# Recurrence over 64-row chunks: state product taken directly, without growth factors; GpSimd's and ScalarE's work beside it re-ordered

**Profile.** The page is one execution under the profiler, slowest core; times in us unless marked ns, Lnnn a source line. Parts: engine busy times, 40 slices in busy tenths (PEclk is TensorE's granted clock), DMA queues, the critical chain, the costliest instruction groups (busy, mean ns, idle before and its releaser), DMA issues.

```text
span 526.7 us, 9659 instructions; the slowest of 8 cores (520.3 to 526.7 us)
## 1 busy us (share of the span) xinstructions
PE 478.7 (91%) x4098; PEld 350.7 (67%) x4098; DVE 326.5 (62%) x505; ACT 289.1 (55%) x403; POOL 78.4 (15%) x60
## 2 busy tenths in 40 slices
PE   0999999698999989899696999989988999999995
PEld 0558777576777746578654787878873467777773
DVE  2997768687677499794214243434444859877842
ACT  4946854819498575534114455545525458666631
POOL 1012232222020000001003124323450000000000
PEclk9999999898999989999768899999998999999999
DMA  8911111031155592016991122394029999999701
GB/s 203 284 41 40 42 40 40 1 70 41 22 99 161 156 271 45 1 74 131 212 300 49 71 93 80 111 296 159 3 85 301 309 358 324 327 337 338 257 0 40
DMA packets 35533, 76.53 MB, mean 145 GB/s; under 512 B 26497, under 2 KB 26497, under 8 KB 31329
## 3 DMA queue, kind: packets, MB, share of 16 engines
q1 hardware_dynamic: 35490, 75.92, 48.1%
HBM read 71.33 MB, written 3.67 MB: 142 GB/s over the span
## 4 chain that ended last, share of the span: by engine, by line
PE 56%; DVE 20%; ACT 12%; issue 7%; DMA 4%; SPq 1%; POOL 0%; DVEq 0%; ACTq 0%
PE bank L1903 9%; PE bank L1881 5%; PE bank L1748 4%; PE bank L1351 4%; PE bank L1886 3%; PE bank L1684 3%; PE bank L1849 3%; PE bank L1627 2%; PE bank L1702 2%; PE bank L1699 2%; DVE xs L424 2%; DVE xprod L422 2%; DMA xT<-in_xT 2%; PE bank L1668 2%; PE bank L1713 1%
## 5 line engine op out<-in xcount | busy, mean ns | idle before, releaser
L1351 PE MATMUL bank<-u_hi,w_hi 128*128 128x512 f32 x160 | 67.7, 423 | 12.4 <-DVE u_lo L963 12.4
L1274 DVE TENSOR_TENSOR ff_lo<-ff,ff_hi 128x1024 fp32r<-128x1024 f32 x56 | 64.9, 1220 | 13.8 <-ACT ff_hi L889 13.8
L889 ACT ACTIVATE ff_hi<-ff 128x1024 fp32r<-128x1024 f32 x56 | 54.7, 1048 | 22.1 <-PE bank L1903 16.2
L1351 PE MATMUL bank<-u_hi,w_lo 128*128 128x512 f32 x160 | 65.6, 410 | 0.0
L1351 PE MATMUL bank<-u_lo,w_hi 128*128 128x512 f32 x160 | 65.5, 409 | 0.0
L1351 PEld LDWEIGHTS bank<-u_hi,w_hi 128*128 128x128 f32 x160 | 31.8, 199 | 25.8 <-issue 18.7
L578 POOL TENSOR_TENSOR wgate_lo<-wgate,wgate_hi 128x512 fp32r<-128x512 f32 x24 | 33.7, 1432 | 81.9 <-ACT wgate_hi L815 81.9
L1351 PEld LDWEIGHTS bank<-u_lo,w_hi 128*128 128x128 f32 x160 | 31.6, 198 | 7.6
L1351 PEld LDWEIGHTS bank<-u_hi,w_lo 128*128 128x128 f32 x160 | 31.6, 197 | 7.4 <-issue 0.5
L1209 DVE TENSOR_TENSOR grow<-bank,cst 64x256 f32<-64x256 f32 x30 | 12.7, 422 | 22.7 <-PE bank L1702 22.5
L560 POOL CAST w_hi<-w_raw 128x1024 fp32r<-128x1024 f32 x8 | 10.5, 1312 | 109.0 <-DMA w_raw<-in_w_z 109.0
(11 more groups left out here) (319 smaller groups left out, 1064.9 us busy)
## 6 DMA issues: line engine op xcount, KB each, us to landing
ff<-in_w_ff_up SPq DMA_DIRECT2D x8, 2048.0 KB, 13.4
ff<-in_w_ff_down SPq DMA_DIRECT2D x8, 2048.0 KB, 14.4
wgate<-in_w_gate SPq DMA_DIRECT2D x8, 1024.0 KB, 6.7
w_raw<-in_w_z SPq DMA_DIRECT2D x10, 512.0 KB, 3.9
xT<-in_xT SPq DMA_DIRECT2D x8, 512.0 KB, 11.0
wout<-in_w_out SPq DMA_DIRECT2D x2, 2048.0 KB, 17.8
own_slot<-in_w_own SPq DMA_DIRECT2D x3, 1024.0 KB, 5.7
wo_mla<-in_w_o_mla SPq DMA_DIRECT2D x1, 2048.0 KB, 13.6
```

Of the source, the lines that this page charges most:

```text
L889: nc.scalar.activation(ff_hi[n % FF_HIS][:, piece], ff[n % FF_SLOTS][:, piece], ACT.Copy).then_inc(s_wh, 1)
L1274: nc.vector.tensor_tensor(ff_lo[n % FF_SLOTS][:, piece], ff[n % FF_SLOTS][:, piece], ff_hi[n % FF_HIS][:, piece].bitcast(F32), ALU.subtrac ...
L1351: ins = mm(ps[2 * b + g], st[b][:, k, :], mv[:, k, t], start=(k == 0 and m == 0), stop=(k == KD - 1 and m == 2))
```

**Starting point.**

| | before |
|---|---|
| median of 3 runs | 527.7 us (526.54 to 531.21) |
| span of the profiled execution, slowest core (core 1) | 526.7 us |
| spans of the 8 cores | 520.3 to 526.7 us |
| TensorE (PE) matmul busy, whole span | 478.7 us (91%) |
| VectorE (DVE), ScalarE (ACT), GpSimd (POOL) busy | 326.5, 289.1, 78.4 us |
| stretch 329 to 341 us (one step of the recurrence), busy | PE 12.00, DVE 5.03, ACT 6.94, POOL 3.61 of 12.00 us; granted clock 1.00 |
| stretch 430 to 460 us (feed-forward), busy | PE 30.00, DVE 26.23, ACT 23.11 of 30.00 us; DMA share 1.00, 327 GB/s |

**Computes.**

```
def step(state, inp):                       # rwkv7_scan
    r_t, w_t, k_t, v_t, a_t, b_t = inp
    sa = einsum('bhvk,bhk->bhv', state, a_t)
    state = (state * w_t[:, :, None, :] + sa[..., None] * b_t[:, :, None, :]
             + v_t[..., None] * k_t[:, :, None, :])
    y_t = einsum('bhvk,bhk->bhv', state, r_t)
    return state, y_t
...
merged = sigmoid(gate_a) * y_a + sigmoid(gate_b) * y_b      # gate_a, gate_b: 1024 -> 1024 projections
h = h + merged @ w_out
f = rms_norm(h, norm_ffn) @ w_ff_up
h = h + square(relu(f)) @ w_ff_down
return rms_norm(h, norm_final)
```

**Patch.** The growth factor and its products, the transposed a and the last w and u are gone. For each chunk n TensorE multiplies the scaled a (`avs`, made by GpSimd) with the state into the bank that holds the product of the masked k-a block and v (`a_state`), VectorE takes the sum out (`s1`), one product applies the inverse (`inverse_product`), ScalarE and VectorE take out u, one product over 128 rows adds both the kv and the bu sums (`kv_and_bu`), and VectorE adds the faded state. The order of the inverses in memory goes by head and chunk, `lak_v` goes over all four quadrants of the array, gate blocks have three slots, the gate's matmuls are placed in four steps between the others, and the loads of the feed-forward weights wait for other events.

```diff
-GATE_SLOTS = 2
+GATE_SLOTS = 3
...
-        def system(c, hd, i):
-            return (c * 2 + hd) * NT + i
+        def system(c, i, m):
+            return (c * 2 + m) * NT + i
...
+        LAK_BANKS, U_BANKS, Y_BANKS = (6, 5), (7, 0), (3, 2)
...
-                sp.wait_ge(s_um, 1)
-                load_ff(0)
-                sp.wait_ge(s_um, 2)
-                load_ff(2)
-                sp.wait_ge(s_gh, 2 * GATES)
-                load_ff(1)
-                sp.wait_ge(s_ue, 1)
+                sp.wait_ge(s_gh, G_PIECES * 6)
                 sp.dma_start(xown[:], a["x_own"]).then_inc(s_late, 16)
                 sp.dma_start(nfin[:], a["norm_final"].partition_broadcast(P)).then_inc(s_late, 16)
+                sp.wait_ge(s_tk, 2 * NT)
+                sp.wait_ge(s_as, NT)
+                load_ff(0)
+                sp.wait_ge(s_xp, NC)
+                load_ff(2)
+                sp.wait_ge(s_gh, 2 * GATES * G_PIECES)
+                load_ff(1)
...
+                def scale_a(i):
+                    if i >= 2:
+                        pool.wait_ge(s_ap, 2 * i - 3)
+                    first = 0 if i else 1
+                    nc.gpsimd.tensor_tensor(avs[:, i % 2].rearrange("p c (m t) -> p c m t", t=CH)[:, :, first:2, :],
+                                            av[:, i, 0].rearrange("p c (m t) -> p c m t", t=CH)[:, :, first:2, :],
+                                            lam[:, :, 2 * i - 1 + first:2 * i + 1].unsqueeze(3).to_broadcast([P, RC, 2 - first, CH]),
+                                            ALU.mult).then_inc(s_as, 1)
+                pool.wait_ge(s_ab, RC)
+                pool.wait_ge(s_sc, NH)
+                scale_a(0)
+                scale_a(1)
                 for n in range(2 * GATES):
+                    for k in range(G_DVE, G_PIECES):
                         pool.wait_ge(s_wh, NZ + 1 + G_PIECES * n + k + 1)
                         nc.gpsimd.tensor_tensor(wgate_lo[n % GATE_SLOTS][:, k, :], wgate[n % GATE_SLOTS][:, k, :], wgate_hi[k][:].bitcast(F32),
                                                 ALU.subtract).then_inc(s_flp, 1)
+                    if n + 2 < NT:
+                        scale_a(n + 2)
...
+                    evac_u(2 * i)
                     if i + 1 < NT:
                         natural_v(i + 1)
+                        round_gate(i + 1, 0)
+                        natural_kb(i + 1, 0)
+                        round_gate(i + 1, 1)
+                    evac_u(2 * i + 1)
                     if i + 1 < NT:
+                        natural_kb(i + 1, 1)
+                        round_gate(i + 1, 2)
+                        round_gate(i + 1, 3)
+                        if i % 2:
+                            gate(i // 2)
...
+                def evac_s1(n):
+                    dve.wait_ge(s_ap, n) if n else dve.wait_ge(s_lv, 1)
+                    nc.vector.tensor_copy(s1[:, n % 2], s1_bank(n).rearrange("p (c v) -> p c v", v=RH)).then_inc(s_s1, 1)
+                def evac_u(n):
+                    i, m = n // 2, n % 2
+                    dve.wait_ge(s_xp, n + 1)
+                    nc.vector.tensor_copy(u_of(i, m, 0), u_bank(n, 0).rearrange("p (c v) -> p c v", v=RH)).then_inc(s_ud, 1)
                 def update(n):
+                    dve.wait_ge(s_tp, n + 1)
+                    total = total_bank.rearrange("p (c v) -> p c v", v=RH)
+                    if n:
+                        dve.wait_ge(s_fd, n)
+                        nc.vector.tensor_tensor(state[:, n % 2], total, faded[:, n % 2], ALU.add).then_inc(s_sd, 1)
+                    else:
+                        nc.vector.tensor_copy(state[:, 0], total).then_inc(s_sd, 1)
+                def fade(n):
+                    dve.wait_ge(s_sd, n + 1)
+                    if n < NC - 2:
+                        nc.vector.tensor_tensor(faded[:, (n + 1) % 2], state[:, n % 2], lam[:, :, n:n + 1].to_broadcast([P, RC, RH]),
+                                                ALU.mult).then_inc(s_fd, 1)
...
+                for i in range(NT):
+                    evac_s1(2 * i)
+                    if i == NT - 1:
+                        mask_r(0)
+                    evac_u(2 * i)
+                    mask_lak(i + 1, 0) if i + 1 < NT else mask_r(1)
                     update(2 * i)
+                    fade(2 * i)
+                    evac_s1(2 * i + 1)
+                    if i + 1 < NT:
+                        mask_lak(i + 1, 1)
+                    evac_u(2 * i + 1)
+                    if i + 1 < NT:
+                        lo_gate(i + 1, 0)
+                        update(2 * i + 1)
+                        fade(2 * i + 1)
...
+                    for c in range(RC):
+                        for e, m in QUADS:
+                            hd = 2 * c + e
+                            ins = mm(s1_bank(2 * i + m)[head(e), c * RH:(c + 1) * RH], lak[own(m), i % 2, hd, :],
+                                     vu[own(m), i % 2, m, hd * RH:(hd + 1) * RH], start=(c == 0), stop=(i == 0 and m == 0), skip_group_check=True)
+                    ins.then_inc(s_lv, 1)
+                def a_state(n):
                     i, m = n // 2, n % 2
+                    pe.wait_ge(s_as, i + 1)
+                    pe.wait_ge(s_lv, i + 1)
                     pe.wait_ge(s_sd, n)
                     for c in range(RC):
+                        for e in range(2):
+                            ins = mm(s1_bank(n)[head(e), c * RH:(c + 1) * RH], avs[head(e), i % 2, c, own(m)], state[head(e), (n - 1) % 2, c, :],
+                                     start=False, stop=True, skip_group_check=True)
+                    ins.then_inc(s_ap, 1)
+                def inverse_product(n):
+                    i, m = n // 2, n % 2
+                    if n == 0:
+                        pe.wait_ge(s_x11l, 32)
+                    pe.wait_ge(s_s1, n + 1)
+                    for c in range(RC):
+                        for e in range(2):
+                            ins = mm(u_bank(n, e)[:, c * RH:(c + 1) * RH], xall[head(e), system(c, i, m), :], s1[head(e), n % 2, c, :],
+                                     start=True, stop=True)
+                    ins.then_inc(s_xp, 1)
+                def kv_and_bu(n):
+                    i, m = n // 2, n % 2
+                    pe.wait_ge(s_nk, 2 * i + 2)
+                    pe.wait_ge(s_ua, n + 1)
+                    pe.wait_ge(s_ud, n + 1)
+                    for c in range(RC):
+                        for e in range(2):
+                            hd = 2 * c + e
+                            ins = mm(total_bank[head(e), c * RH:(c + 1) * RH], kbn[:, i % 2, c, m, head(e)], vu[:, i % 2, m, hd * RH:(hd + 1) * RH],
+                                     start=True, stop=True)
+                    ins.then_inc(s_tp, 1)
...
-                natural_a(0)
                 natural_kb(0, 0)
+                natural_kb(0, 1)
                 lak_v(0)
-                gate_quarter(0, 0)
-                natural_kb(0, 1)
-                pq_products(0)
-                natural_v(1)
                 for i in range(NT - 1):
-                    if (i, 1) not in GATES_AFTER:
-                        gate_quarter(i, 1)
-                    growth(2 * i)
-                    natural_a(i + 1)
-                    growth(2 * i + 1)
+                    if i:
+                        a_state(2 * i)
                     lak_products(i + 1)
+                    inverse_product(2 * i)
+                    gate_step(i, 0)
+                    natural_v(i + 1)
+                    kv_and_bu(2 * i)
+                    gate_step(i, 1)
+                    a_state(2 * i + 1)
                     natural_kb(i + 1, 0)
-                    state_product(2 * i)
+                    gate_step(i, 2)
+                    inverse_product(2 * i + 1)
+                    natural_kb(i + 1, 1)
+                    gate_step(i, 3)
+                    kv_and_bu(2 * i + 1)
                     lak_v(i + 1)
-                    if (i + 1, 0) not in GATES_AFTER:
-                        gate_quarter(i + 1, 0)
-                    natural_kb(i + 1, 1)
-                    state_product(2 * i + 1)
-                    pq_products(i + 1)
-                    if i + 2 < NT:
-                        natural_v(i + 2)
+                a_state(NC - 2)
                 r_products(0)
-                growth(NC - 2)
                 r_products(1)
-                state_product(NC - 2)
-                pe.wait_ge(s_pqa, NT)
-                for m in range(2):
-                    pe.wait_ge(s_sb, m + 1)
-                    for c in range(RC):
-                        ins = mm(ps[0][own(m), c * P:(c + 1) * P], av[:, NT - 1, 0, c, own(m)], sbd[:, m, c, :], start=True, stop=True)
-                ins.then_inc(s_um, 1)
-                gate_quarter(NT - 1, 0)
-                pe.wait_ge(s_ue, 1)
-                for e in range(NH):
-                    for m in range(2):
```

(160 more changed lines are left out.)

165 lines of the change are left out of this document (64 added, 101 removed).

**Forecast.** The prediction took the kernel as bound by TensorE's program order where the change acts. Its sum was 527.7 - 20 (loop work) + 2 (new stalls) - 5 (tail) - 1 (head) = 503.7, given as 503 us, range 494 to 514.

**After the run.** The edit saved 3.7% of the run time.

The changed kernel takes 509.44 us in the median of four runs (the lowest 508.32 us), against 528.0 us before. One of the four, 546.92 us, fell in the chip's slower state and is left out of the ratio: 0.9634, 95% interval 0.9586 to 0.9682, about 19 us faster. The prediction was 503 us, range 494 to 514.

What follows compares the result with a forecast made beforehand.

Steps and rivals of the forecast that it cites:

- TensorE's program order: In the recurrence loop: TensorE busy 12.00 of 12.00 us of a step's stretch, the other compute engines 5 us or more free.
- work less in a step: Recurrence loop: 3.2 us of TensorE busy time goes per step, counted as 2.7 to 2.9 for overlap, about 20 over seven.
- new stalls: Recurrence loop: the new chain per chunk was allowed 1 to 3 us of new stalls, taken off the gain.
- The growth products: Recurrence loop: both growth products go, 10.2 us over 15 calls, 1.4 us per step.
- the transposes of a: Recurrence loop: these transposes go from each step, 5.3/8 = 0.7 us.
- the inverse: Recurrence loop: about 0.6 of 2.0 us per step goes, since its moving side halves to 64 columns.
- The strongest counter-case: Loop: uncovered chunk chain takes 6.3 us instead of 4.9; a late feed-forward load eats the tail's gain; about 529 us.
- the tail: After the loop, up to the first reduction of y: separate w and u rounds go, about 5 us less.
- The head: Before the loop: gains 1 us, as the masks no longer stand behind the gate's low part.
- The feed-forward layer: After the recurrence: TensorE-bound at full DMA use, loads released by the same events or earlier, so the gain should pass through.

**Why the prediction held, and where a step of it missed.**

**The main cause of the gain: less TensorE work in a loop that TensorE bounds.** An undisturbed step of the loop fell from 12.11 to 9.89 us, and seven of them make 15.5 of the roughly 19 us. The prediction took the loop as bound by TensorE's program order and counted the products that go. That holds. With eight more products of 0.47 us behind each chunk's sum, a step of the recurrence grew from 9.89 to 10.82 us, 0.93 us for 0.94 us of work. With `lak_v` over two quadrants at a time instead of four it took 0.24 us more, and the step grew by 0.27. Work added is paid in full; that the work taken out came back in full is read from this. The loop's median over the cores fell from 90.2 to 70.8 us, 19.4 us, which is the whole of the measured gain of 19.3 us (the ratio, 0.9634, of 528.0 us).

**The size of the loop's gain came out of two errors against each other.** The forecast was 2.7 to 2.9 us of work less in a step, and 1 to 3 us of new stalls over the loop. An undisturbed step before, by its chain, takes 12.11 us (329.10 to 341.21), after 9.89: 2.2 us less. The growth products gave 1.22, the transposes of a 0.59, `lak_v` 0.40 and the inverse 0.4 (forecast 0.6); against them the gate matmuls, now in four groups of three and no longer two of six, grew from 2.97 to 3.18 us a step, and the transposes of k and b from 1.03 to 1.18. That part of the cost wasn't in the forecast. In return the new stalls of 1 to 3 us did not come, and some of the old ones went, which nobody had forecast: seven steps of 9.89 are 69.2 us of the 70.8, while before seven of 12.11 were 84.8 of 90.2. 7 times 2.2 and about 4 us of stalls make the 19.4. Two places hold most of the 4 us. The first step took 13.3 to 14.6 us before, at a granted clock of 0.91 over 291 to 303 us (core 1), and takes 9.2 now (at 1.00 over 290 to 300 us, core 4); in both kernels the product with the state is left out for its first chunk. The third took 13.1 us before, 1.0 more than an undisturbed one: at 311.8 to 316.9 us a gate's sigmoid with its table load (1.28 us), a rounding and a low part on GpSimd stood in the chain, and the new order has none of it on the path. So the loop's number came out near the forecast partly by luck.

**The strongest counter-case, that the chain of each chunk is not covered, did not come.** The chain of waits names the fading of the state, 0.96 us in each step, and it looks like this very case. With the fading moved behind the next s1 a step stayed at 9.89 us and the loop's median at 70.8 us: TensorE had three groups of work in the same 1.9 us. A chain that can be followed through VectorE doesn't show that TensorE had nothing to do.

**The step that missed is the tail.** For the tail, from the last `lak_v` to the first reduction of y, the prediction took off about 5 us, since separate rounds for the last w and u go; the tail's median went from 14.6 to 13.8 us, 0.8. The forecast looked at the rounds that go and not at what the spreading of the own state reads (`sbd`, the state times the decay, laid out block-diagonal for the outputs of the own rows). Before, it read PSUM and took 0.41 and 0.44 us an operation, with GpSimd's bonus and gain operations already beside it. The change makes it read the finished state in SBUF, and with both operands in SBUF it slows beside GpSimd, to 2.67 us for the first pair and 1.85 to 2.90 for the second. TensorE stands still for 2.20 us behind the first (core 4), and some of its groups behind it run at about 1.05 us and not 0.61 (`kv_and_bu` 1.07 us); the granted clock is 0.93 over 362 to 369 us and 0.85 over 369 to 377, means of stretches at 1.2 and at 2.4 GHz. On three cores `kv_and_bu` kept its 0.64 us, and there the tail is 12.6 us and not 13.8. With nothing altered but GpSimd's bonus work held until the state is spread, the second pair took 0.85 us and the tail 11.1 us; this contention explains 2.7 of the missing 4.2 us. In that run 1.0 us is lost again in the norm, where a VectorE product with two SBUF operands then meets GpSimd and takes 1.25 us instead of 0.42. The first pair, beside GpSimd's last low parts of the gate, still takes 1.92 us there against 0.85 alone; by an estimate from these two times that is another 1.1 us, which no run took out. What is left is small and open.

The trace has the form of a lock: the second pair's operations end 0.3 us after GpSimd's at 370.93 and 372.34 us. In the same tail VectorE's copy of s1 from PSUM takes 0.42 us and the state's update, with one operand in PSUM, 0.42, while GpSimd works. The Trainium skill, page "SBUF — State Buffer", section "Who interferes with whom", says that a VectorE instruction with two SBUF inputs contends with a GpSimd instruction that reads SBUF, and calls the port pair that they share an exclusive lock. The trace agrees: 2.90 against 0.85 us for the pair with two SBUF inputs, and ends that follow GpSimd's as above.

**The head** gave 1.1 us (4.75 to 3.68), as forecast (1 us): the masks of the first step stand ahead of the gate's low part. **The feed-forward layer** passed the gain through: the rest of the kernel takes 128.1 us before and 128.8 after.

**Still open.** On most cores TensorE stops once for 1.4 to 2.5 us in the loop, "issue" in the profile, while w_out is loaded at a DMA share of 0.9 to 1.0 (core 4: 2.51 us at 344.00, and the next groups at 1.05 us, 83% granted clock over 343 to 353 us). The kernel before has such a stop too (1.68 us at 343.92 on core 1). The change didn't make it, and its cause wasn't tried. After, it falls in the sixth step on every core that has it, and that step takes 10.3 to 14.2 us, which is nearly all of the loop's spread between cores, 69.4 to 73.3 us. The trace has a hint: the DMA queue that the profile marks "instruction" moves a packet of 16 KB from 344.06 to 344.99 us on core 4, and TensorE goes on at 346.51; on all six cores it goes on 1.2 to 1.5 us behind the end of such a packet, and these packets lie some 3 to 10 us apart. That it waits for instructions while the weights fill the queues is likely by this, and not shown.

**What to carry to other kernels.**

Where one engine is full in its program order, count the groups that go and those that grow, a split run of matmuls among them, and take them from the chain of one undisturbed step; then look at one more place, each operation whose operand moves from PSUM to SBUF. A VectorE operation that gets its second SBUF operand has to be looked at together with what GpSimd does at that moment. Holding GpSimd back only moves the meeting if the next stretch has such an operation too (the norm, 1.25 us against 0.42). A hidden operation can stand in the chain of waits: move it off and see whether the step shortens.

**What the runs showed of the hardware.**

- A VectorE tensor_tensor over 64x256 with both operands in SBUF took 0.42 us alone and 0.7 to 1.5 us beside GpSimd's tensor_tensor; with one operand in PSUM it took 0.41 to 0.44 beside GpSimd. The state's update over 128x256, with one operand in PSUM, took 0.42 us beside GpSimd. The fading of the state (128x256, two SBUF operands) took 0.42 us in even chunks, GpSimd idle, and 0.96 in odd ones, GpSimd at the gate's low parts.
- A stop of TensorE of 1.4 to 2.5 us, with nothing in the profile that it waited for, ended 1.2 to 1.5 us behind a 16 KB packet of the instruction queue on all six cores that had it, at a DMA share of 0.9 to 1.0 (core 4: 0.98 over 343 to 347 us).
- Sixteen 64x64x64 fp32 products took 0.67 us over four quadrants in turn and 0.91 us over two at a time.
- Sixteen instructions (eight fp32 products) of 128x64 stationary and 64 columns took 0.47 us on constants in one fixed bank right behind a group of the same kind, and 0.61 to 0.64 us in that group.
- Twelve 512-column matmuls took 2.97 us in two groups between other shapes and 3.18 us in four.
